# Half of the products of four output tiles issued inside the second attention, in open accumulation banks

## The diff under test

Of output tiles 0 to 3 the products with groups 0 to 3 (12 matmuls each) are issued inside the attention: tiles 0 and 1 between `weights2(2)` and `outputs2(2)`, tiles 2 and 3 between `outputs2(2)` and `weights2(3)`. Their four banks stay open until the products with groups 4 to 7 follow after `outputs2(3)`. Tiles 4 to 7 are made as before. The number of matmuls and of weight chunks is the same; the weight tiles are packed in the new order. ScalarE splits weights up to three chunks past the last early product before it rounds groups 4 to 7, and VectorE up to two chunks past it before it makes their rests.

```diff
@@ -1250,6 +1250,23 @@
+            def output_half(n, z):
+
+                if z == 0:
+                    bc["ao", n] = opened()
+                b = bc["ao", n]
+                for j, (c, end, w) in enumerate(tiles(("ao", n) if z else ("ao first", n), "at_w_o_p", range(4 * z * P, 4 * z * P + 4 * P, P),
+                                                      [(n * P, P)])):
+                    k = 4 * z + j
+                    weights(c)
+                    if n == 0:
+                        pe.wait_ge(s_xl, 56 + k + 1)
+                    i = mm3(b.ap[:, 0:T1], w, X2.at(k * T2 + NM, T1), k == 0, k == KT - 1)
+                    if end or j == 3:
+                        ends(i, ("ao", n) if k == KT - 1 else None, c if end else None)
+                if z:
+                    closed(b, ("ao", n))
+
@@ -1259,11 +1276,17 @@
             outputs2(1)
             scores2(3)
             weights2(2)
+            for n in range(2):
+                output_half(n, 0)
             outputs2(2)
+            for n in range(2, 4):
+                output_half(n, 0)
             weights2(3)
             outputs2(3)
-            for n in range(KT):
-                dense(("ao", n), X2, T1, KT, "at_w_o_p", n * P, P, (s_xl, 56) if n == 0 else None, xo=NM)
+            for n in range(4):
+                output_half(n, 1)
+            for n in range(4, KT):
+                dense(("ao", n), X2, T1, KT, "at_w_o_p", n * P, P, xo=NM)
@@ -1877,6 +1900,7 @@    (ScalarE)
             weights2(3)
             outputs2(3)
+            ahead(("ao first", 3))
             rounded2(3, 4)
```

## What the kernel has to compute

```python
def dsa_attention(h, w_in, q_g, k_g, w_o, cos, sin, topk):
    ...
        logits = jnp.where(valid[:, :, None, None, :], logits, -jnp.inf)
        p = jax.nn.softmax(logits, axis=-1).astype(v.dtype)
        o = jnp.einsum("bqgrk,bqkgd->bqgrd", p, vg)
        return o.reshape(B, Q_BLOCK_2, ATT_Q_W)
    ...
    return out @ w_o

def second_block(...):
    ...
            h = h + dsa_attention(hn, at_w_in[j], at_q_g[j], at_k_g[j], at_w_o[j], cos, sin, topk)
        h = h + 0.5 * swiglu(rms_norm_2(h, g[2]), ffn_w_in[i, 1], ffn_w_out[i, 1])
    return h[:, N_META:]
```

## Where the time went without the edit

| what | value |
|---|---|
| median time | 1675.89 us |
| the profiled execution's own time | 1672.4 us |
| its span, first to last instruction | 1670.4 us |
| mean granted TensorE clock | 0.961 |
| TensorE busy | 1536.7 us (92%) |
| chain that ended last, share of TensorE | 79% |
| matmuls of the projection in 1470 to 1480 us | 86 |
| first matmul of the projection | starts at 1453.91 us |
| twelfth matmul (last of group 3) and thirteenth (first of group 4) | start at 1455.32 and 1455.59 us |
| VectorE, rests of groups 0 to 3 | 1442.65 us, 1.43 us |
| VectorE, rests of groups 4 to 7 | 1455.11 us, 1.43 us |
| ScalarE, last copy of turned probabilities of job 2 | 1446.70 us, 0.60 us |
| VectorE, last normalized probabilities of job 3 | 1445.08 us, 0.76 us |

### Profiler output for the unedited kernel

One profiled execution on the slowest core, in us unless ns is written; L12 is line 12 of the kernel. 1 busy time (PEld: TensorE's weight loads), 2 busy tenths in 40 slices (PEclk: granted clock), 3 DMA queues, 4 the chain that ended last, 5 costly groups with the idle time before them and its releaser, 6 DMA issues.

```text
span 1670.4 us, 35683 instructions
## 1 busy us (share of the span) xinstructions
PE 1536.7 (92%) x14631; PEld 1459.4 (87%) x14631; DVE 1105.3 (66%) x1664; ACT 832.3 (50%) x1436; POOL 325.6 (19%) x349
## 2 busy tenths in 40 slices
PE   7886899999999969997986999999999997799998
PEld 7774699999999968776775999999999996499998
DVE  6964477665866457885567766547665579577753
ACT  5555554454544337843443544445444544665442
POOL 0602221112111123342210211011111132021100
PEclk9987799999999989999998999999999998899999
DMA  7540155555555533330001555555555542055553
GB/s 242 175 147 1 39 188 178 190 186 168 177 170 173 186 129 114 126 115 28 4 4 56 172 177 177 180 175 165 175 172 182 163 139 76 17 185 189 188 180 126
DMA packets 67698, 235.34 MB, mean 141 GB/s; under 512 B 8272, under 2 KB 11472, under 8 KB 67536
## 3 DMA queue, kind: packets, MB, share of 16 engines
q1 hardware_dynamic: 66096, 231.31, 42.1%
q10 hardware_dynamic: 1440, 1.76, 0.4%
HBM read 230.94 MB, written 1.05 MB: 139 GB/s over the span
## 4 chain that ended last, share of the span: by engine, by line
PE 79%; DVE 12%; issue 5%; ACT 3%; POOL 1%; DMA 0%; DVEq 0%; POOLq 0%; ACTq 0%
PE ps L499 77%; DVE w_lo L1898 2%; PE ps L507 1%; DVE rs L2437 1%; DVE cacc L2024 1%; DVE xraw L2281 1%; PE ps L889 1%; ACT sR L1441 1%; POOL sq L2837 0%; DVE scr L2640 0%; DVE ZZ L2405 0%; ACT w_hi L1281 0%; DVE sR L2135 0%; DVE hn L2269 0%; DVE sR L2129 0%
## 5 line engine op out<-in xcount | busy, mean ns | idle before, releaser
L1898 DVE TENSOR_TENSOR w_lo<-w_raw,w_hi 128x1024 fp32r<-128x1024 f32 x434 | 602.9, 1393 | 79.1 <-ACT w_hi L1281 79.0
L1281 ACT ACTIVATE w_hi<-w_raw 128x1024 fp32r<-128x1024 f32 x434 | 455.8, 1051 | 191.5 <-PE ps L499 183.2
L499 PE MATMUL ps<-x_hi,w_hi 128*128 128x272 f32 (+1 forms) x1800 | 521.3, 290 | 11.9 <-DVE w_lo L1898 11.8
L499 PE MATMUL ps<-x_hi,w_lo 128*128 128x272 f32 (+1 forms) x1800 | 517.6, 288 | 0.0
L499 PE MATMUL ps<-x_lo,w_hi 128*128 128x272 f32 (+1 forms) x1800 | 516.3, 287 | 0.0
L499 PEld LDWEIGHTS ps<-x_hi,w_hi 128*128 128x128 f32 x1800 | 342.7, 190 | 16.8 <-DVE w_lo L1898 12.4
L499 PEld LDWEIGHTS ps<-x_lo,w_hi 128*128 128x128 f32 x1800 | 342.1, 190 | 0.3
L499 PEld LDWEIGHTS ps<-x_hi,w_lo 128*128 128x128 f32 x1800 | 342.4, 190 | 0.0
L499 PE MATMUL ps<-f_prod_hi,w_lo 128*128 128x272 f32 (+1 forms) x880 | 251.0, 285 | 0.0
L499 PE MATMUL ps<-f_prod_hi,w_hi 128*128 128x272 f32 (+1 forms) x880 | 250.8, 285 | 0.0
L499 PE MATMUL ps<-f_prod_lo,w_hi 128*128 128x272 f32 (+1 forms) x880 | 250.2, 284 | 0.0
(11 more groups left out here) (390 smaller groups left out, 2266.8 us busy)
## 6 DMA issues: line engine op xcount, KB each, us to landing
w_raw<-w_dram SPq DMA_DIRECT2D x434, 512.0 KB, 3.4
h<-x_dram SPq DMA_DIRECT2D x4, 256.0 KB, 5.5
out_dram<-h SPq DMA_DIRECT2D x1, 1024.0 KB, 4.7
cs<-consts_dram SPq DMA_DIRECT2D x1, 704.0 KB, 7.6
cs<-consts_dram ACTq DMA_DIRECT2D x1, 552.5 KB, 3.5
cs<-consts_dram SPq DMA_DIRECT2D x1, 436.0 KB, 9.7
cs<-consts_dram SPq DMA_DIRECT2D x1, 400.0 KB, 3.1
Xc<-kcT ACTq DMA_DIRECT2D x2, 128.0 KB, 5.3
```

What stands on the lines that cost most here:

```text
L499: return pe.matmul(o, lhsT, rhs, start=start, stop=stop)
L1281: act.activation(hi_at(n), raw_at(n), ACT.Copy).then_inc(s_hi, 1)
L1898: dve.tensor_tensor(lo_at(n), raw_at(n), hi_at(n).bitcast(F32), ALU.subtract).then_inc(s_lo, 1)
```

## A guess before measuring

TensorE was taken to bound the kernel: attention 5.2, projection -5.6, hole 3.7 less 0.15 give 3.2 us slower, 4.7 us in the mean with the clock's probable fall. Predicted 1680.6 us, range 1676.3 to 1684.5 us.

## Timing with the edit

About level: a run takes 0.29% more time than it did.

The changed kernel takes 1678.12 us (median of 20 runs, 1674.08 to 1683.12) for 1672.95 us before (20 runs, 1671.55 to 1677.4). The ratio is 1.0029, 95% interval 1.0021 to 1.0038: slower by about 0.3%, or 4.9 us. The median before, taken from three runs, was 1675.89 us; with 20 runs it is 2.9 us lower.

What follows compares the result with a forecast made beforehand.

Steps and rivals of the forecast that it cites:

- the one real hole: TensorE's 4.36 us wait for VectorE's normalized probabilities, ahead of job 2's turning; the early products come behind it.
- the attention grows by the 48 moved matmuls: In the attention: 48 matmuls at 0.116 us each add 5.6 us, of which little can be hidden.
- The hidden part: At job 2's output: 0.4 us saved where early products would let ScalarE's last copy finish.
- the forecast 5.2: The attention ends 5.2 us later, after the hidden time is taken off the moved matmuls.
- the hole behind the attention: Ahead of group 4's products: nothing covers the wait and ScalarE splits two chunks first; 0.15 us grows to about 3.7.
- three chances in four: Chance given that TensorE's clock falls in the new hole behind the attention, costing 1.5 to 2.7 us.
- the stated bound: Upper end of the 1.5 to 2.7 us forecast for half pace behind the new hole.
- some 3 us of standing still: Before, the clock fell about 3 us after TensorE stopped, so a 3.7 us hole will probably make it fall too.
- the clock in job 2's turning behaves as before: Around job 2's turning: the clock falls in the 4.36 us hole as before the change.
- the sum: Whole kernel: 3.2 us slower from attention, projection and hole; with the clock's fall 4.7 us slower in the mean.
- The strongest way to the other side: Clock back before job 2's turning (about 2.9 us for 5.29), new hole near 1.6 us: about 1674 us.

## Looking back

### Why the prediction was right

The main cause of the 4.9 us that the change costs by the ratio (1678.12 us for 1672.95): the early products were put where TensorE had nothing to wait for, and taken from the place where they covered a wait. The wait of 4.36 us for VectorE's normalized probabilities lies ahead of them, and it was 4.36 us after the change too. Behind the attention's last product the wait for the fifth input group grew from 0.15 to 3.35 us, 1.99 us of it two weight splits that ScalarE now makes first (VectorE's own early split ends as late as the rounding behind them); and in that wait TensorE's clock fell to 1.2 GHz, so that 6.2 us of the work behind it in one execution and 4.2 us in another ran at half pace. The price of the fallen clock was measured: with the wait filled by 27 idle matmuls the same stretch took 235.29 us for 238.04 us, 2.75 us less.

- That the change puts no work into the one real hole, ahead of job 2's turning: right. With the same 48 matmuls moved ahead of that turning, the wait for the probabilities was gone, one of 1.59 us for a bank stood in its place, and the kernel took 1673.01 us for 1673.52 before the change on the same chip (ratio 1.0000, interval 0.9987 to 1.0012), although the hole of 3.35 us behind the attention was still there.
- That the attention grows by the 48 moved matmuls, 5.6 us, less 0.4 us hidden: the first is right, as putting 12 of them back shortened it by 1.42 us, their own time. The hidden part was too large: job 2's output went from 3.09 to 2.94 us, 0.15 us. Between executions with the same turning of job 2 the attention grew from 12.60 to 18.39 us, 5.8 us for the forecast 5.2; the projection lost about as much as it gained, so only the 0.15 us was left of the move.
- That the hole behind the attention grows from 0.15 to about 3.7 us: right in kind, 3.35 us in both traces. Without the early splits of ScalarE and VectorE it was 1.61 us, so they are 1.74 us of it, and one block of 12 matmuls put back behind the attention covered 1.61 us.
- That such a hole will probably (three chances in four) make the clock fall, at a cost of 1.5 to 2.7 us: it fell in both traces of the change, with 6.2 and 4.2 us of work at half pace, 3.1 and 2.1 us by half of that, the first above the stated bound. The reason given, some 3 us of standing still, does not carry: with the early splits left out the clock fell 0.8 us into a wait of 1.61 us, and with one block put back it did not fall in a wait of 1.74 us.
- That the clock in job 2's turning behaves as before: not so in each execution. The turning took 4.11 us in one, and in the other 5.29 us, which it took before. As the same kernel shows both, that is chance and no work of the change.
- That the sum is 4.7 us slower in the mean: the ratio says 4.9 us (interval 3.5 to 6.4), the medians 5.2 us. The predicted time, 1680.6 us, was 2.5 us high because the three-run median of before that it built on was 2.9 us high. That the sum comes so near is in part luck: the hidden part was forecast 0.25 us too large and the hole 0.35 us too long, two errors that nearly cancel, and the fall of the clock, counted at three quarters, came in every trace that has this hole. By the rows the loss would be 5.1 us in one trace; in the other it is 4.7 us only because job 2's turning took 1.18 us less.

The strongest way to the other side, a clock that is back before job 2's turning and a hole near 1.6 us, did not come about: the hole was 3.35 us in both traced executions, and the clock rose only within the turning in one and behind it in the other.

Open: how often the clock falls in the new hole. It fell in both profiled executions of the changed kernel and in that of the kernel with the blocks moved ahead of job 2's turning, which has the same hole; the other runs show only a mean clock for the whole span (0.952 to 0.961 in 20 runs). Open too is the last microsecond: with the early splits left out and one block put back behind the attention, TensorE waited only 0.81 us there, and the kernel took 1675.05 us for 1673.52, ratio 1.0008 with an interval from 0.9994 to 1.0023.

### What to carry to other kernels

Before work is moved forward to fill a hole, find in the order of the engine on which side of the hole its place lies, and ask what the same work covers where it stands now. Products that need nothing new are the cover for the wait of the ones behind them; keep one block of them there. An engine's look-ahead work (here two splits, 1.99 us) belongs behind the short operation that another engine waits for, but early enough that it does not itself become the wait (0.81 us here, with the early splits left out and one block put back). Count the banks too: the blocks moved ahead of the turning waited 1.59 us for one.

### What the runs showed of the hardware

The clock's fall was not a matter of the hole's length alone. In the hole of 3.35 us behind the attention it fell to 1.2 GHz after 2.75 us in one execution of the changed kernel, after 0.75 us in another, and after 2.8 us with the blocks moved ahead of job 2's turning. With the early splits left out it fell 0.8 us into a hole of 1.61 us; it did not fall in one of 1.74 us (one block put back), of 1.59 us (blocks moved ahead) or of 0.81 us (splits left out and block put back). In the hole of 4.36 us ahead of job 2's turning it fell in all seven traces that have it, after 3.0 to 3.1 us in four and after 3.7 us in three. The window in which it fell 0.75 us after TensorE stopped at 1455.87 us (changed kernel, second trace):

```profile
1456.00:1457.00 1.00, 0.00 (x0) 0.81 0.00 0
```

The mean of 0.81 puts the fall at 1457 - 0.19 / 0.5 = 1456.6 us. After work came back the clock took 2.8 to 6.2 us to rise again. Counted from its fall, the low stretch lasted 6.8 us in seven of these eleven cases and 3.4 us in the other four; the part of it that lies in the hole costs nothing. So the fall 0.75 us into the hole left 4.2 us of slow work, and the fall 2.75 us into it 6.2 us.

The Trainium skill (TensorE: Matmul & The Clock Gate, "What's actually happening") says that the two states are 1.2 and 2.4 GHz, chosen by recent activity, and that the monitor which chooses runs freely and does not start anew with the kernel. The first agrees with the granted clocks of 0.50 and 1.00 here; the second would explain that the same hole is met at different points, and no run here shows it directly. For a reader of profiles this means that a single trace gives one draw of the clock's price, here 1.4 to 3.1 us for each fall, by half of the work at low clock, and that two traces should be compared at equal low stretches.
